# One row block in place of two for expert items of 128 slots, with a loop of their own

**Trace summary.** How to read it: one execution, slowest core, us unless ns; L and a number is a source line. 1 busy time by engine, 2 the same in 40 slices (tenths; PEclk the granted TensorE clock), 3 DMA queues, 4 the chain that set the end, 5 groups by cost and what they waited for, 6 DMA issues and landing times.

```text
span 2057.3 us, 39422 instructions
## 1 busy us (share of the span) xinstructions
PE 1983.8 (96%) x15010; PEld 1852.7 (90%) x15010; DVE 778.3 (38%) x1950; ACT 660.3 (32%) x1124; POOL 202.2 (10%) x210
## 2 busy tenths in 40 slices
PE   6999999998699999999999999999999999999997
PEld 5677788877689999999999999999999999999997
DVE  4343467423455445554455442222222222221114
ACT  4222345323155444554555441111111111111113
POOL 0000000001111111111111111111111111110010
PEclk9999989999799999999999999999999999999999
DMA  5223834132799899988999898878888877777765
GB/s 189 74 77 130 266 87 108 54 103 93 275 366 325 296 321 331 330 305 315 322 333 321 297 327 298 288 278 285 288 279 288 269 249 263 254 251 249 267 233 194
DMA packets 241867, 507.96 MB, mean 247 GB/s; under 512 B 13703, under 2 KB 14343, under 8 KB 241792
## 3 DMA queue, kind: packets, MB, share of 16 engines
q1 hardware_dynamic: 224704, 457.91, 63.3%
q0 software_dynamic: 16000, 47.31, 8.1%
q10 hardware_dynamic: 1120, 2.16, 0.3%
HBM read 469.55 MB, written 46.33 MB: 251 GB/s over the span
## 4 chain that ended last, share of the span: by engine, by line
PE 77%; DMA 1%; DVE 1%; issue 1%; ACT 1%; SPq 0%; POOL 0%; DVEq 0%; ACTq 0%; POOLq 0%
PE ps L1834 45%; PE ps L1843 12%; PE ps L1884 3%; PE ps L1882 3%; PE ps L1883 3%; PE ps L1816 3%; PE ps L1725 2%; PE ps L1912 1%; PE ps L1727 1%; PE ps L1726 1%; DMA weights<-in_w_down 1%; PE ps L1749 1%; PE ps L1804 1%; PE ps L1737 0%; PE ps L1888 0%
## 5 line engine op out<-in xcount | busy, mean ns | idle before, releaser
L1834 PE MATMUL ps<-xg,weights 128*128 128x128 f32 (+3 forms) x8192 | 975.5, 281 | 0.7 <-DVE xg L1154 0.7
L1834 PEld LDWEIGHTS ps<-xg,weights 128*128 128x128 f32 x8192 | 968.0, 191 | 2.7 <-issue 1.1
L1843 PE MATMUL ps<-hidden,weights 128*128 128x136 f32 (+2 forms) x2048 | 271.8, 286 | 0.0
L1843 PEld LDWEIGHTS ps<-hidden,weights 128*128 128x128 f32 x2048 | 258.7, 190 | 0.0
L1624 DVE TENSOR_SCALAR glu<-ps,b_up_t 128x128 f32<-128x128 f32 (+3 forms) x256 | 74.1, 352 | 480.3 <-PE ps L1834 480.3
L1348 ACT ACTIVATE glu_sigmoid<-glu 128x512 f32<-128x512 f32 (+3 forms) x64 | 42.1, 658 | 491.8 <-DVE glu L1624 491.8
L1264 POOL DMA_INDIRECT acc_d<-y_rows,row_index_now x62 | 92.4, 1490 | 923.9 <-ACT y_rows L1390 417.2
L1610 DVE TENSOR_TENSOR w_down_rest<-weights,w_down_rest 128x1024 fp32r<-128x1024 f32 x128 | 148.1, 1219 | 32.2 <-ACT w_down_rest L1333 32.2
L1339 ACT ACTIVATE weights_r<-weights 128x1024 fp32r<-128x1024 f32 x128 | 129.5, 1050 | 11.0 <-DVE w_down_rest L1610 7.5
L1333 ACT ACTIVATE w_down_rest<-weights 128x1024 fp32r<-128x1024 f32 x128 | 124.2, 1041 | 12.6 <-DMA weights<-in_w_down 12.6
L1629 DVE TENSOR_SCALAR lin<-ps,b_up_t 128x128 f32<-128x128 f32 (+3 forms) x256 | 74.1, 352 | 113.5 <-PE ps L1834 111.9
(11 more groups left out here) (258 smaller groups left out, 2094.4 us busy)
## 6 DMA issues: line engine op xcount, KB each, us to landing
weights<-in_w_up SPq DMA_DIRECT2D x128, 2048.0 KB, 8.8
weights<-in_w_down SPq DMA_DIRECT2D x64, 2048.0 KB, 9.8
weights<-in_w_in SPq DMA_DIRECT2D x3, 2048.0 KB, 9.4
xt<-in_x SPq DMA_DIRECT2D x8, 512.0 KB, 4.4
qk_d<-stage_rounded SPq DMA_DIRECT2D x16, 256.0 KB, 2.5
qk_d<-stage_rest SPq DMA_DIRECT2D x16, 256.0 KB, 2.8
q_stack<-qk_d SPq DMA_DIRECT2D x16, 256.0 KB
k_stack<-qk_d SPq DMA_DIRECT2D x16, 256.0 KB
```

The source lines that it names most:

```text
L1834: last = pe.matmul(o, raw[c][:, k, t * P:(t + 1) * P], xg[:, k, 0:w], start=(k == 0), stop=(k == KT - 1))
L1843: last = pe.matmul(o, raw[c][:, k, t * P:(t + 1) * P], hid[:, k, 0:w], start=(k == 0), stop=(k == KT - 1))
```

**Old kernel.**

| What | Before |
| --- | --- |
| Median of 3 runs (lowest to highest) | 2060.66 us (2050.19 to 2061.16) |
| The profiled execution's own time, and its span | 2058.92 us, 2057.3 us |
| TensorE busy, share of the span | 1983.8 us, 96% |
| VectorE, ScalarE busy | 778.3 us (38%), 660.3 us (32%) |
| Up products of all items (L1834) | 8192 matmuls, 975.5 us |
| One of the three products of the split down (L1882) | 256 matmuls, 16 in an item |
| Transposes of gathered rows (L1816) | 504 matmuls, 97.5 us, 277 ns each |

**Computes.**

```python
def moe_ffn(h, w_router, b_router, w_up, b_up, w_down, b_down):      # h: 1024 tokens of 1024
    logits = (hf @ w_router).astype(jnp.float32) + b_router.astype(jnp.float32)
    top_vals, top_idx = lax.top_k(logits, TOP_K)                     # 4 of 32 experts
    gates = jax.nn.softmax(top_vals, axis=-1)
    ...
    def expert_block(args):
        xb, e = args
        a = xb @ w_up[e] + b_up[e]                                   # 1024 x 2048
        return clamped_swiglu(a) @ w_down[e] + b_down[e]             # 1024 x 1024
    ys = lax.map(expert_block, (xs, block_e)).reshape(n_rows, D)
    contrib = ys.astype(jnp.float32) * row_gate[:, None]
    out = jax.ops.segment_sum(contrib, row_tok, num_segments=T + 1)[:T]
```

**Modification.** An item of 128 slots whose successor also has 128 slots prepares it with one block: the comparison covers 128 slots, the product, the index, the transposes and the copies one block in place of two. The last item of the class, whose successor is wider, prepares two blocks, in a loop of its own. The class counts at least 2 items now. The gather keeps both blocks; the second block's indices are set once to a number out of bounds.

```diff
 CW = 512
 NCH = 6
 SLOTS = 160
-MAX_ITEMS = 57 + 3
+MAX_ITEMS = 57 + 4
 ITEMS = 64
 WIDTHS = (128, 136, 152, SLOTS)
 NCLS = len(WIDTHS)
...
         posm = m.take("position", [P, NT, NE], F32)
         tab = m.take("item_table", [P, ITEMS], I32)
         tbf = m.take("item_base", [P, ITEMS], F32)
-        nit = m.take("class_last", [NE, NCLS + 1], I32)
+        nit = m.take("class_last", [NE, NCLS + 2], I32)
         bup = m.take("b_up_t", [P, 2 * KT, NE], F32)
         bdt = m.take("b_down_t", [P, KT, NE], F32)
         bdn_at = m.at
...
 
         with nc.Block() as block:
             def class_ends(eng):
-                return [eng.value_load(nit[0:1, c:c + 1], min_val=c + 1, max_val=MAX_ITEMS) for c in range(NCLS)]
+                return [eng.value_load(nit[0:1, c:c + 1], min_val=c + 2, max_val=MAX_ITEMS) for c in range(NCLS)]
 
             def last_item(eng):
                 return eng.value_load(nit[0:1, NCLS:NCLS + 1], min_val=NCLS - 1, max_val=MAX_ITEMS)
 
             def by_width(eng, ends, item):
 
+                last_narrow = eng.value_load(nit[0:1, NCLS + 1:], min_val=1, max_val=MAX_ITEMS)
                 first = 0
-                for w, last in zip(WIDTHS, ends):
+                for w, last, blocks in zip((P, *WIDTHS), (last_narrow, *ends), (1, 2, 2, 2, 2)):
                     with eng.Fori(first, last) as i:
-                        item(i, w)
+                        item(i, w, blocks)
                     first = last
 
             def before_last(eng, i, w, n_items):
...
                                            psum[4 + 2 * half + b][0:BLK[b], :], ACT.Copy,
                                            scale=gc[0:BLK[b], b:b + 1]).then_inc(s_ye, 1)
 
-                def item(i, w):
+                def item(i, w, blocks):
                     sigmoids(i, w)
                     with before_last(act, i, w, n_items):
-                        x_evac(act, i + 1, 0)
+                        x_evac(act, i + 1, 0, blocks)
                         y_evac(i, w)
 
                 def row_scale(source, j):
...
                 dve.tensor_tensor(ex[:], ex[:], msk[:], ALU.mult).then_inc(s_gv, 1)
 
                 dve.wait_ge(s_dp, 3)
-                done(dve.tensor_scalar(cu[:], psum[3][0:NE, NCLS:2 * NCLS], 1.0, None, ALU.max))
+                dve.tensor_scalar(cu[:, 0:1], psum[3][0:NE, NCLS:NCLS + 1], 2.0, None, ALU.max)
+                done(dve.tensor_scalar(cu[:, 1:], psum[3][0:NE, NCLS + 1:2 * NCLS], 1.0, None, ALU.max))
                 dve.tensor_copy(cb[:, 0:1], cu[:, 0:1])
                 done(dve.tensor_tensor(cb[:, 1:], cu[:, 1:], cu[:, 0:NCLS - 1], ALU.add))
                 done(dve.tensor_tensor(cb[:, 2:], cb[:, 2:], cb[:, 0:NCLS - 2], ALU.add))
...
                 done(dve.tensor_scalar(tsum[:], tsum[:], NOBODY, None, ALU.mult))
                 done(dve.scalar_tensor_tensor(out=row2[:, 1, :], in0=row2[:, 1, :], scalar=float(SLOTS), in1=tsum[:],
                                               op0=ALU.mult, op1=ALU.subtract))
-                dve.tensor_scalar(nit[:, NCLS:], cb[:, NCLS - 1:], -1.0, None, ALU.add)
+                dve.tensor_scalar(nit[:, NCLS:NCLS + 1], cb[:, NCLS - 1:], -1.0, None, ALU.add)
+                dve.tensor_scalar(nit[:, NCLS + 1:], cb[:, 0:1], -1.0, None, ALU.add)
                 done(dve.tensor_copy(nit[:, 0:NCLS], cb[:]))
                 assert step[0] == N_ROW
 
...
                 dve.sem_inc(s_hf, 1)
                 dve.memset(gn[:], 0.0).then_inc(s_gn, 1)
 
-                def position_col(i):
+                def position_col(i, blocks):
+                    slots = P if blocks == 1 else SLOTS
                     e = dve.value_load(tab[0:1, bass.ds(i, 1)], min_val=0, max_val=NE - 1)
                     dve.wait_ge(s_ip, i + 1)
                     dve.tensor_scalar(pcol[:].unsqueeze(2), posm[:, :, bass.ds(e, 1)], tbf[:, bass.ds(i, 1)], None,
...
 
                     dve.wait_ge(s_pc, i + 1)
                     for t in range(NT):
-                        last = dve.tensor_scalar(sel[:, t, 0:SLOTS], ios[:], pcol[:, t:t + 1], None, ALU.is_equal)
+                        last = dve.tensor_scalar(sel[:, t, 0:slots], ios[:, 0:slots], pcol[:, t:t + 1], None, ALU.is_equal)
                     last.then_inc(s_sel, 1)
 
-                def index(i):
+                def index(i, blocks):
+                    token = psum[4][:, 0:2 * blocks].rearrange("p (b a) -> p b a", a=2)
                     dve.wait_ge(s_ip, i + 2)
-                    dve.tensor_scalar(ixs[:], psum[4][:, 0:4].rearrange("p (b a) -> p b a", a=2)[:, :, 0], float(BIGI), None,
-                                      ALU.add).then_inc(s_is, 1)
+                    dve.tensor_scalar(ixs[:, 0:blocks], token[:, :, 0], float(BIGI), None, ALU.add).then_inc(s_is, 1)
                     dve.wait_ge(s_is, i + 1)
-                    dve.tensor_tensor(ixn[:], ixs[:], psum[4][:, 0:4].rearrange("p (b a) -> p b a", a=2)[:, :, 1],
-                                      ALU.add).then_inc(s_ix, 1)
-
-                def x_in(i):
+                    dve.tensor_tensor(ixn[:, 0:blocks], ixs[:, 0:blocks], token[:, :, 1], ALU.add).then_inc(s_ix, 1)
+
+                def x_in(i, blocks):
                     e = dve.value_load(tab[0:1, bass.ds(i, 1)], min_val=0, max_val=NE - 1)
                     for b in range(2):
                         dve.wait_ge(s_rw[b], 16 * i + 16)
                     dve.wait_ge(s_cur, i + 1)
-                    for b in range(2):
-                        dve.tensor_copy(gn[0:BLK[b], b:b + 1], rows[b][0:BLK[b], bass.ds(e + D, 1)]).then_inc(s_gn, 1)
-                    x_evac(dve, i, 1)
+                    for b in range(blocks):
+                        dve.tensor_copy(gn[0:BLK[b], b:b + 1],
+                                        rows[b][0:BLK[b], bass.ds(e + D, 1)]).then_inc(s_gn, 2 // blocks)
+                    x_evac(dve, i, 1, blocks)
 
                 def weight_rest(i, c):
                     for q in range(4):
...
                     dve.tensor_tensor(hid[:, 4 * part:4 * part + 4, 0:w], tm[:, :, 0:w], sg[:, :, 0:w],
                                       ALU.mult).then_inc(s_hf, 1)
 
-                position_col(0)
-                index(0)
+                position_col(0, 1)
+                dve.memset(ixn[:, 1:2], BIGI)
+                index(0, 1)
                 bias_tables()
                 e = dve.value_load(tab[0:1, 0:1], min_val=0, max_val=NE - 1)
                 ends = class_ends(dve)
...
                 x_evac(dve, 0, 1, 1)
                 dve.wait_ge(s_rw[1], 16)
 
-                def item(i, w):
+                def item(i, w, blocks):
                     e = dve.value_load(tab[0:1, bass.ds(i, 1)], min_val=0, max_val=NE - 1)
                     with before_last(dve, i, w, n_items):
-                        position_col(i + 1)
+                        position_col(i + 1, blocks)
                     evac(i, w, 0, e)
                     if w == P:
                         dve.tensor_copy(selx[:], pme[:, bass.ds(e, 1)].to_broadcast([P, P])).then_inc(s_bs, 1)
...
                     dve.tensor_copy(ixc[:], ixn[:])
                     dve.tensor_copy(gc[:], gn[:]).then_inc(s_cur, 1)
                     with before_last(dve, i, w, n_items):
-                        index(i + 1)
+                        index(i + 1, blocks)
                     for c in range(1, 4):
                         evac(i, w, c, e)
                         if w == P:
...
                         dve.sem_inc(s_wb, 8)
                         dve.sem_inc(s_ul, 2)
                     with before_last(dve, i, w, n_items):
-                        x_in(i + 1)
+                        x_in(i + 1, blocks)
 
                 def scaled_rows(dst, src, j):
                     dve.wait_ge(s_fa2, 2 * j + 2)
...
                           stop=True).then_inc(s_dp, 1)
 
 
-                def index_product(i):
+                def index_product(i, blocks):
                     pe.wait_ge(s_sel, i + 1)
-                    for b in range(2):
+                    for b in range(blocks):
                         for t in range(NT):
                             last = pe.matmul(psum[4][:, 2 * b:2 * b + 2], sel[:, t, b * P:(b + 1) * P], tok2[:, t, :],
                                              start=(t == 0), stop=(t == NT - 1))
...
                                 last.then_inc(s_dt, 1)
                         last.then_inc(s_pd, 1)
 
-                def split_down(i):
+                def split_down(i, blocks):
 
                     for part in range(2):
                         pe.wait_ge(s_ul, 2 * i + part + 1)
...
                                 if k % 2 == 0:
                                     pe.wait_ge(s_wc, 8 * i + 4 * (c - 4) + k // 2 + 1)
                                 if part == 0:
-                                    x_transpose(k + 4 * (c - 4))
+                                    x_transpose(k + 4 * (c - 4), blocks)
```

(8 more changed lines are left out.)

**After the run.** New time over old: 0.9927, so faster.

The changed kernel takes 2038.9 us (median of 20 runs, 2034.29 to 2049.4) against 2054.68 us before (20 runs, 2050.19 to 2062.5). The ratio is 0.9927, with a 95% interval of 0.9917 to 0.9938: 13 to 17 us faster. The 2060.66 us that stood ahead of the prediction was the median of the first three runs of before, and it lies 6 us above the median of twenty.

What follows compares the result with a forecast made beforehand. TensorE was taken to bound the kernel where the change acts: 15 x 1.08 = 16.2 us gained, a little lost in the first item, 0 to 2 us for the new loop, giving 2045 us, range 2035 to 2054 us.

Steps and rivals of the forecast that it cites:

- The main cause: In the narrow items TensorE bounds the kernel, so TensorE work taken from an item should shorten it almost one for one.
- the work of VectorE and ScalarE: Shorter comparisons, index additions and copies on these two engines were said to lie off the path and bring nothing.
- The price of a transpose: In the split down of narrow items, one transpose was put at 0.11 us; eight go per item, 0.88 us.
- The price of half an index product: In each narrow item, half of the index product's 16 matmuls go, put at 0.20 us of 0.40 us.
- The sum: Over the 15 narrow items' successors of their own width, 1.08 us an item was to give 16.2 us.
- The new loop: One more loop on three engines, its entry priced at 0 to 2 us against the gain.
- The weights: Weights were to come at most a fortieth of an item closer together, for which the DMA has room.
- The first item: In the first narrow item a little of the gain is lost, absorbed by TensorE's 4.1 us wait for VectorE.
- The time itself: The whole kernel after the change was predicted to take 2045 us, with 0.77 chance of over 0.5% faster.

**Why the prediction was right, and where it fell short.**

**The main cause.** The gain (2054.68 to 2038.9 us) is TensorE's own work in the narrow items, and nothing else that was changed. TensorE was busy without a gap in items 2 to 15 of the class before (593.41 of 593.41 us) and after (578.66 of 578.66 us), so each matmul that went shortened the item by what it took. With the transposes and copies halved alone, an item fell from 42.39 to 41.53 us, and the kernel took 2039.6 us; with the index work halved alone, the item fell to 42.19 us, and the kernel took 2051.15 us. The two differences of the item, 0.85 and 0.20 us, add up to the 1.05 us of the whole change. With only the work of VectorE and ScalarE reduced, the item stayed at 42.39 us and the kernel at 2054.21 us. The kernel before took 2053.95 us beside these runs.

**The price of a transpose** was forecast at 0.11 us, from steps of the split down with and without a pair. It measured 0.107 us. The duration of a transpose in the profile is 0.277 us, and by it the transposes would have been worth 15 x 8 x 0.277 = 33 us, 2.6 times the 12.8 us (15 x 0.85) by the items' length. The matmuls here overlap, so what a transpose costs is the 0.107 us by which it lengthens the item. The Trainium skill, "TensorE: Matmul & The Clock Gate", Part 4, in a sentence that names a 128x128 bf16 transpose, gives about 275 ns as its duration in the context of one kernel; the f32 transposes here last about as long, 276 to 277 ns.

**The price of half an index product** (the 16 matmuls that turn the comparison into token numbers) was forecast at 0.20 us, half of 0.40 us, and measured 0.20 us with the index work halved alone. These matmuls have two columns, and 16 of them take 0.40 us, 0.025 us each. The Trainium skill, "TensorE: Matmul & The Clock Gate", Part 1, says that the distance between starts never falls below about 25 ns however few the columns; the trace agrees, with 0.40 us for 16 before and 0.21 us for 8 after.

**The sum.** It was 15 x 1.08 = 16.2 us. The fourteen items after the first gave 14.75 us, 1.053 us each, and the ratio of 0.9927 is 15.0 us of 2054.68 (13 to 17 us by its interval).

**The new loop** was priced at 0 to 2 us and cost none: alone, it left the fourteen items at 593.41 us and the kernel at a ratio of 0.9992 (0.9976 to 1.0008).

**The weights** were said to have room to come closer together. The DMA share rose from 0.90 to 0.93 in these items, and TensorE waited for no weights.

**The first item** is the step that was not borne out as put. It was said to lose a little of its 1.08 us, since TensorE waits there for VectorE. In the two profiled executions it fell by 2.25 us (51.56 to 49.31), more than the matmuls explain. But this item scatters with identical work: 51.56 us in the kernel before and 49.68 us with only the loop added. So its 2.25 us are not to be put to the change. The wait itself, in the kernel with only the loop added and in the changed kernel:

```profile
575.24 0.43 PE L1821 MATMUL ps<-ident,xg_rows 128*128 128x128 f32 x2 [2.88 <-DVE lin L1633]
```

```profile
573.81 0.41 PE L1821 MATMUL ps<-ident,xg_rows 128*128 128x128 f32 x1 [3.97 <-DVE lin L1633]
```

It ends 38.34 us after the item's first up product in the one (575.24 - 536.90) and 38.40 us after it in the other (573.81 - 535.41), no earlier, and TensorE waits 3.97 us in place of 2.88 us. From the end of the wait to the next item it is 11.34 us and 10.91 us. So the wait took what was saved ahead of it, and about 0.4 us of the 1.05 us was left: more than a little was lost. That rests on one execution of each; with only the work of VectorE and ScalarE reduced the item agrees (38.37 and 11.32 us), and in the kernel before the wait ended later, at 39.37 us.

**The time itself** was forecast as 2045 us and came out 6 us lower, at 2038.9 us. The change was nearly right (15.7 us forecast, 15.8 us between the medians), and an agreement that close is partly luck, as the interval is 13 to 17 us; the level it was taken from, 2060.66 us by three runs, was 6 us higher than the 2054.68 us of twenty.

**What to carry to other kernels.**

Where TensorE runs without a gap over a stage, price what is taken from it by the distance between starts, with and without it, in two steps of that stage that are otherwise alike; the durations of the rows overlap, and here they would have given over twice the gain. Work taken from engines that TensorE does not wait for in that stage may be left out of the sum, as it could here. An item in which TensorE does wait needs a sum of its own: what is saved ahead of the wait may be lost in it. Before two profiled executions are subtracted, cut them at the same instruction and look at what differs ahead of the first changed one: here 2.87 us of 20.0 us lay there.

**What the runs showed of the hardware that was not expected.**

The first narrow item varied by about 2 us with the same work. In the middle of its split down TensorE waits for VectorE, and in the wait or soon behind it its granted clock falls to half. From the windows view of the kernel before, the wait, the stretch behind it and the rest of the item:

```profile
574.00:577.80 3.80, 0.00 (x0) 0.00 (x0) 3.77 (x8) 3.80 (x5) 0.00 (x0) 0.80 1.05 386
577.81:582.99 5.18, 5.18 (x16) 3.99 (x17) 2.75 (x7) 2.31 (x6) 0.00 (x0) 0.50 1.05 386
582.99:590.00 7.01, 7.01 (x33) 5.74 (x31) 2.25 (x11) 0.84 (x2) 0.00 (x0) 0.99 0.91 326
```

And of the kernel with only the loop added, where the wait was 2.88 us in place of 4.13 us, from its end on:

```profile
575.24:576.20 0.96, 0.96 (x5) 0.79 (x6) 0.93 (x2) 0.80 (x1) 0.00 (x0) 1.00 1.06 390
576.20:579.57 3.37, 3.37 (x11) 2.58 (x10) 1.82 (x6) 1.41 (x5) 0.00 (x0) 0.51 1.06 387
579.57:586.58 7.01, 7.01 (x33) 5.71 (x31) 2.25 (x11) 0.84 (x2) 0.00 (x0) 0.99 1.05 385
```

The clock is 0.50 to 0.51, the level of 1.2 GHz, for 5.18 us in the one and for 3.37 us in the other, and 0.99 after that, near 2.4 GHz. A step of the split down with a pair, 0.91 us at full clock, took 1.71 us in the slow stretch (579.57 to 581.28 in the timeline of before). The Trainium skill, "TensorE: Matmul & The Clock Gate", Part 1, says that a gate on TensorE's clock lets half of the pulses pass after idle time and all of them after activity, at 1.2 and 2.4 GHz; the trace agrees with the two levels, at 0.50 and 0.99, behind a wait of 4.13 us. The wait was 1.25 us longer in the kernel before than in the other, and the work behind it, the same in both, took 0.85 us more (12.19 and 11.34 us); together that is about the difference of the two items, 1.88 us. So in these two executions the wait cost more than its own length, and not by the same amount.
